# Sums cut into pieces between products, roots taken a tile later, and filler products in TensorE's waits

### What does this kernel compute?

```python
def rmsnorm(x, g):
    x32 = x.astype(jnp.float32)
    y = x32 * lax.rsqrt(jnp.mean(x32 * x32, axis=-1, keepdims=True) + NORM_EPS)
    return (y * g.astype(jnp.float32)).astype(x.dtype)
...
    # retention, the normalisation of each head (4 heads of 512)
    mu = jnp.mean(o, axis=-1, keepdims=True)
    var = jnp.mean(jnp.square(o - mu), axis=-1, keepdims=True)
    o = ((o - mu) * lax.rsqrt(var + NORM_EPS)).reshape(B, S, H * dv).astype(h.dtype)
    return (jax.nn.silu(g) * o) @ w_out
...
    # each layer
    x = x + (1 + gt_m)[:, None, :] * rmsnorm(y, norm_g[l, 1])
    h = adaln_in(x, norm_g[l, 2], sh_f, sc_f)
    y = conv_ffn(h, ffn_w_up[l], ffn_conv_w[l], ffn_conv_b[l], ffn_w_down[l])
    x = x + (1 + gt_f)[:, None, :] * rmsnorm(y, norm_g[l, 3])
```

### What was edited?

The variance sums of a head are no longer one block between two tiles: they are made in four parts among the matmuls of the next head's last tile. The spreading of a head's root moves from behind tile 0 into tile 1 of the next-but-one head, and the vector and scalar work that uses it moves to match. The sums of the first end are placed one by one among the last products. At the ends, fillers are added before and between the last sums, and the later ones are changed from `keep_clock` (a float32 product of 384 columns) to `keep_clock_split` (one pass of 512 columns) in larger numbers. The halo unit gets one filler and the unit behind it four.

```diff
+            def variance_part(h, j):
+                if j == 0:
+                    pe.wait_ge(o_sqd, h + 1)
+                    if h > 0:
+                        pe.wait_ge(o_norm, h)
+                for i in range(4):
+                    last = pe.matmul(bank(7)[0:QB, COLUMNS + j:COLUMNS + j + 1], o_sq[:, i, QB * j:QB * j + QB],
+                                     mean_d[:, 0:1], start=(i == 0), stop=(i == 3))
+                if j == W // QB - 1:
+                    last.then_inc(ms_turned, 1)
+
             def head_variance(h):
-                pe.wait_ge(o_sqd, h + 1)
-                if h > 0:
-                    pe.wait_ge(o_norm, h)
-                mean_columns(o_sq, range(4), bank(7)[:, COLUMNS:]).then_inc(ms_turned, 1)
+                for j in range(W // QB):
+                    variance_part(h, j)
...
+                        if h > 1 and t == 1 and k == 3:
+                            root_spread(W, W // QB, bank(7))
+                        if h > 0 and t == 3 and k % 2 == 0:
+                            variance_part(h - 1, k // 2)
                     last.then_inc(w_done, 1)
-                    if h > 1 and t == 0:
-                        root_spread(W, W // QB, bank(7))
                     if h > 0 and t == 0:
                         head_mean(h - 1)
-                    if h > 0 and t == 2:
-                        head_variance(h - 1)
...
-            def keep_clock_split(n):
+            def keep_clock_split(n, b=5, source=G2):
 
-                w = w_r[:, 0, 0, :]
+                w = source[:, 0, :]
                 for _ in range(n):
-                    pe.matmul(bank(5), w[:, 0:P], w[:, 0:512], start=True, stop=True)
+                    pe.matmul(bank(b), w[:, 0:P], w[:, 0:512], start=True, stop=True)
...
             def last_sums(end):
 
                 n_tok = ENDS[end][3]
                 parts = n_tok // QB
+                source = G if end == 0 else G2
+                keep_clock_split(2, 2, source)
                 pe.wait_ge(y_sqd, KT * end + KT)
                 column_sums(0, sums[:, 0, KT - 1], parts, stop=True).then_inc(ms_turned, 1)
+                keep_clock_split(1, 2, source)
                 pe.wait_ge(y_out, KT * end + KT)
                 column_sums(1, sums[:, 1, KT - 1], parts)
                 pe.wait_ge(xy_set, XY_BEFORE[end] + KT - FOLDED[end])
                 column_sums(2, sums[:, 2, KT - 1], parts, stop=True).then_inc(xy_turned, 1)
+                keep_clock_split(3, 2, source)
                 root_spread(n_tok, parts, bank(6))
-                if end == 2:
-                    keep_clock_split(3)
-                else:
-                    keep_clock(1)
+                keep_clock_split(5, 5, source)
                 root_spread(n_tok, parts, bank(7))
-                if end == 2:
-                    keep_clock_split(12)
-                else:
-                    keep_clock(4)
+                keep_clock_split(12, 5, source)
...
-                    if i == 15 and j == 2:
-                        folded_sums(0)
-                    if i == 15 and j == 6:
-                        next_sums(0)
+                    if i == 15 and 1 <= j < 4:
+                        folded_sums(0, [j - 1])
+                    if i == 15 and 5 <= j:
+                        next_sums(0, [j - 5])
...
+                if s in (HALO_AT, HALO_AT + 1):
+                    keep_clock_split(1 + 3 * (s - HALO_AT), s % 2)
                 pe.wait_ge(sc_prob, s + 1)
...
-                    if h > 1 and t == 1:
-                        gated_hi(h - 2)
                     if h > 0 and t == 1:
                         center_square(h - 1)
+                    if h > 1 and t == 2:
+                        gated_hi(h - 2)
...
+                    if h > 2 and t == 0:
+                        v.wait_ge(r_lo, h - 2)
...
                     if h > 0 and t == 0:
                         center(h - 1)
-                    if h > 1 and t == 0:
+                    if h > 1 and t == 1:
                         normal(h - 2)
-                    if h > 1 and t == 1:
-                        gated_lo(h - 2)
                     if h > 0 and t == 3:
                         deviation(h - 1)
+                    if h > 1 and t == 3:
+                        gated_lo(h - 2)
```

More of the change, by code:

```diff
@@ L767, in column_sums, with folded_sums, next_sums @@
                 return last
-            def folded_sums(end):
+            def folded_sums(end, which=range(3)):
                 parts = ENDS[end][3] // QB
                 pe.wait_ge(sums_set, end + 1)
-                for q in range(3):
+                for q in which:
                     column_sums(q, sums[:, q, 0], parts, start=q < 2)
-            def next_sums(end):
+            def next_sums(end, which=range(3)):
                 parts = ENDS[end][3] // QB
```

### What does the profiler show before the change?

One profiled execution on the slowest core, in us unless ns is written; L12 is line 12 of the kernel. 1 busy time (PEld: TensorE's weight loads), 2 busy tenths in 40 slices (PEclk: granted clock), 3 DMA queues, 4 the chain that ended last, 5 costly groups with the idle time before them and its releaser, 6 DMA issues.

```text
span 886.0 us, 15573 instructions; the slowest of 8 cores (879.0 to 886.0 us)
## 1 busy us (share of the span) xinstructions
PE 831.0 (94%) x6223; PEld 770.8 (87%) x6223; DVE 632.4 (71%) x1057; ACT 380.8 (43%) x701; POOL 117.3 (13%) x127
## 2 busy tenths in 40 slices
PE   4389999999999999999988999999999999999997
PEld 2277998888899999899986999999997878899975
DVE  2885875877957775797876999999876362543377
ACT  2355560313332223334355666665543463333365
POOL 0000000000000000000003555553002100122210
PEclk9699999999999999999998999999998998999999
DMA  8998773345257676977781788887963333488895
GB/s 241 345 307 249 233 218 105 130 141 169 72 193 229 220 240 186 302 258 217 209 295 32 247 272 268 274 272 237 337 235 95 120 120 106 164 265 292 291 308 191
DMA packets 58165, 192.45 MB, mean 217 GB/s; under 512 B 6172, under 2 KB 12653, under 8 KB 57838
## 3 DMA queue, kind: packets, MB, share of 16 engines
q1 hardware_dynamic: 49712, 177.67, 62.0%
q10 hardware_dynamic: 8382, 13.80, 5.4%
HBM read 187.72 MB, written 3.72 MB: 216 GB/s over the span
## 4 chain that ended last, share of the span: by engine, by line
PE 59%; DVE 18%; DMA 9%; issue 7%; ACT 4%; POOL 1%; SPq 1%; ACTq 0%; DVEq 0%; POOLq 0%
PE ps L503 13%; PE ps L504 13%; PE ps L505 13%; PE ps L848 9%; DMA raw<-in_stream 7%; DVE w_split L1434 3%; ACT w_split L1082 2%; DVE raw L1417 2%; PE ps L993 2%; DMA raw_first<-in_stream 2%; PE ps L921 2%; DVE raw_first L1417 1%; PE ps L567 1%; POOL small L1962 1%; PE ps L765 1%
## 5 line engine op out<-in xcount | busy, mean ns | idle before, releaser
L1434 DVE TENSOR_TENSOR w_split<-raw,w_split 128x1024 fp32r<-128x1024 f32 x164 | 208.6, 1277 | 55.0 <-ACT w_split L1082 53.9
L1082 ACT ACTIVATE w_split<-raw 128x1024 fp32r<-128x1024 f32 x164 | 172.5, 1056 | 148.0 <-DMA raw<-in_stream 103.6
L503 PE MATMUL ps<-tokens,w_split 128*128 128x260 f32 (+1 forms) x448 | 146.0, 326 | 13.5 <-DVE tokens L1492 11.5
L505 PE MATMUL ps<-tokens,w_split 128*128 128x260 f32 (+1 forms) x448 | 143.0, 319 | 0.0
L504 PE MATMUL ps<-tokens,w_split 128*128 128x260 f32 (+1 forms) x448 | 142.5, 318 | 0.0
L1417 DVE SCALAR_TENSOR_TENSOR raw<-raw,c_row 128x1024 f32<-128x1024 f32 x96 | 117.0, 1224 | 21.8 <-DMA raw<-in_stream 21.7
L503 PE MATMUL ps<-h_layer,w_split 128*128 128x260 f32 x384 | 110.3, 287 | 4.9 <-POOL h_layer L1998 4.9
L504 PE MATMUL ps<-h_layer,w_split 128*128 128x260 f32 x384 | 108.5, 282 | 0.0
L505 PE MATMUL ps<-h_layer,w_split 128*128 128x260 f32 x384 | 108.5, 282 | 0.0
L503 PEld LDWEIGHTS ps<-tokens,w_split 128*128 128x128 f32 x448 | 86.5, 193 | 22.7 <-issue 11.1
L504 PEld LDWEIGHTS ps<-tokens,w_split 128*128 128x128 f32 x448 | 86.7, 194 | 6.0
(11 more groups left out here) (242 smaller groups left out, 1678.4 us busy)
## 6 DMA issues: line engine op xcount, KB each, us to landing
raw<-in_stream SPq DMA_DIRECT2D x312, 512.0 KB, 5.4
raw_first<-in_stream SPq DMA_DIRECT2D x16, 512.0 KB, 16.6
raw<-in_xt SPq DMA_DIRECT2D x8, 512.0 KB, 5.0
x_keys<-in_x ACTq DMA_DIRECT2D x2, 1528.0 KB, 17.8
gs_dram<-spare ACTq DMA_DIRECT2D x16, 130.0 KB, 4.7
silu_g<-gs_dram ACTq DMA_DIRECT2D x1, 2080.0 KB, 10.5
x_keys<-in_x SPq DMA_DIRECT2D x1, 1040.0 KB, 12.5
qtab<-in_qtab ACTq DMA_DIRECT2D x1, 1040.0 KB, 9.7
```

The source lines that it names most:

```text
L503: pe.matmul(o, wh, xh, start=first, stop=False)
L505: return pe.matmul(o, wl, xh, start=False, stop=last)
L1082: act.activation(split(m)[:, 0, :], landed(act, PLACE[m]), ACT.Copy).then_inc(w_hi, 1)
L1434: v.tensor_tensor(split(m)[:, 1, :], landed(v, PLACE[m]), split(m)[:, 0, :].bitcast(F32), ALU.subtract).then_inc(raw_used, 1)
```

### What were the times without the change?

| | before |
|---|---|
| time, median of 3 | 888.75 us |
| the profiled execution: time / span of its slowest core | 887.88 us / 886.0 us |
| TensorE matmul, weight load busy | 831.0 us (94%), 770.8 us (87%) |
| VectorE / ScalarE / GpSimd busy | 632.4 / 380.8 / 117.3 us |
| TensorE instructions | 6,223 |
| chain that ended last: TensorE / VectorE / DMA / issue | 59% / 18% / 9% / 7% |
| mean granted clock, core 0 | 0.972 |

### What did the forecast say?

TensorE, busy 94% of the span, was taken as the bound. Halo 3.0 x 0.67, first two ends 2.0 x 0.7, third end 0.2 and heads 0.8 gave 4.4 us, so 884.3 us, between 880.8 and 888.2.

### Faster or slower?

The kernel needs nearly the same time, 0.29% more.

The changed kernel takes 892.03 us (median of 6 runs) against 890.03 us for the kernel before (median of 6 runs, of the same chips): a ratio of 1.0029, 95% interval 1.0015 to 1.0043, so 0.29% slower. Medians hold runs in which the cores of a die had a lower clock; the ratio is of undisturbed runs. The execution that was profiled took 892.15 us; its slowest core is now core 7.

The account below looks back on a forecast made before the run.

Parts of the forecast that it names:

- the term for the reordered vector work: In the heads: moving the vector work takes nothing away and shortens no operation, so it was counted at nothing.
- The halo unit: Around the ninth attention unit: if fillers hold the clock, minus 3.0 us after their own cost; two chances in three.
- The ends: Root spreads and last sums at full clock: 1.0 us at each of the first two ends, 0.3 us at the third.
- The heads' variance sums: In the heads: two half-clock stretches after variance sums cost 3.2 us, of which 0.8 us was counted as gain.
- The way to the other side that was named: First two ends: clock falls anyway, 17 fillers delay second spread and first product 1 to 2 us each; 891.5 us.

### Why was the prediction wrong?

The prediction was 884.3 us (faster, between 880.8 and 888.2); measured were 892.03 us against 890.03 us, 0.29% slower. The step that failed is the term for the reordered vector work, which was put at nothing because it "takes nothing away and shortens no operation". No operation changed its length, but the reordering moved one that TensorE waits for, and that alone costs the changed kernel 0.77%.

**The main cause: the low part of head 1's gate comes after the last head tile, and the first output product waits for it.** That product needs the gates of heads 0 and 1, and says so in the code by a wait on the count of low parts. Before, VectorE made the low part of head 1 two tiles before the end of the heads, and TensorE went from the last head tile to the first output product without a gap. The change puts it at the last tile, in VectorE's program order behind the taking of that tile and behind the root of another head. The 3.4 us are a chain that can be added up from the trace: taking the tile 0.5, the root on GpSimd 1.0, the diagonal 0.4, the low part 1.2 us, and the gaps between them. The product starts 3.39 us after the last tile is taken instead of 0.53 us before it, by the mean of the eight cores: 3.9 us. From the taking of the last tile on, TensorE's granted clock is at 0.50, that is 1.2 GHz, for 5.9 us by the mean, against 0.0 us before. Of these, 4.6 us come after the first output product has begun, which is 2.3 us more of lost work. Only 1.2 us of that are still there at the last tile of the first end; TensorE waited 2.2 us for split weights on the way before and 1.2 us after, so part of the lateness falls into waits that were there anyway. Shown by two kernels: the kernel before with the low part alone moved to the last tile took 900.96 us against 891.18 us (ratio 1.0109, 1.0064 to 1.0155); the changed kernel with the low part alone a tile earlier took 887.18 us against 891.18 us (0.9952, 0.9936 to 0.9969), with no half-speed time left between 400 and 430 us. From 1.0029 to 0.9952 the late low part costs the changed kernel 0.77%, some 6.9 us, taken from two comparisons on different chips. In the traces, from the first head tile to the last tile of the first end, it is 125.1 us changed and 119.3 us with the low part a tile earlier, 5.8 us less; where the last 1.1 us go was not followed.

It could have been read from the diff: `gated_lo` goes from tile 1 to tile 3, behind `deviation`, which waits for GpSimd, and the first output product begins with a wait on `r_lo` for 2. The Trainium skill, page "Perfetto Trace Analysis", section "Optimization Strategy", tells to find the gaps of the engine one optimizes for, and what releases it. Here the trace before showed no gap, and the trace after shows one of 3.44 us released by the low part: the same question has to be put to the order after the change, before it runs.

**The halo unit: right in kind, smaller on the mean.** Predicted was 3.0 us with a chance of two in three. All cores hold their clock between 725 and 752 us now (half-speed time 4.7 us by the mean before, none after). On core 0, from the first scores to the last output tile, it is 50.06 us before and 47.25 us after: 2.8 us. By the mean it is 1.8 us, since three of the eight cores had no fall there before. These three took 46.89 us before and take 47.25 or 47.26 us now, so the fillers cost them 0.4 us. The kernel before with these fillers alone came to 47.36 us by the mean, so the gain is theirs.

**The ends: smaller, and the third gives nothing.** Predicted were 1.0 us at each of the first two (counted at 0.7 of that) and 0.2 to 0.3 us at the third. The clock does hold: half-speed time around the first end fell from 6.8 to 0.9 us and around the second from 6.8 to 0.4 us by the mean. But only 0.45 us and 0.8 us are left some products later, as the chain of VectorE, ScalarE and GpSimd is not faster. At the third end the first product starts 1.2 us earlier and the 100th 0.2 us later: on core 0 the chain now runs through VectorE and ScalarE, which make the products' input, up to 769.8 us, where before it ran through the fillers to the first product.

**The heads' variance sums: nothing.** Predicted were 0.8 us from a better clock. Half-speed time between 360 and 400 us is 4.3 us before and 4.7 us after, and from the first to the last head tile it is 61.1 us before and 61.8 us after. Each piece is four sums of single columns, the products around it go on, and the clock falls there all the same on four of the eight cores. One execution says little here: the changed kernel with the low part a tile earlier had no half-speed time in this stretch in one profiled execution and 3.8 us in another. On one chip and with the old order of the vector work, it was 5.6 us with the pieces and 5.4 us with one block.

**The way to the other side that was named was another one.** It was a clock that falls at the ends in spite of 17 fillers, which would then hold up the spread of the second root. (The change puts 23 at each end; six of them stand before the spread of the first root.) On six of the eight cores the clock did not fall at the first end. On core 7 it did, at 476.4 us, and the fillers do delay the second spread: its diagonal was ready at 478.00 us, and it began at 478.74 us. This is the chain of that core, with L530 for the spreads and L768 for the fillers:

```profile
475.98 0.62 PE ps L530 x2
476.60 2.13 PE ps L768 x5
478.74 0.88 PE ps L530 x2
```

Five fillers took 2.13 us, 0.43 us each. The Trainium skill, page "TensorE: Matmul & The Clock Gate", section "Wait — 56ns, not 53.3ns?", gives 426.7 ns from start to start for 512-column matmuls at 1.2 GHz and 215.7 ns at 2.4 GHz; the trace agrees with the first.

Without the late low part the sum would have held in direction and roughly in size: 4.4 us predicted, 4.0 us measured (891.18 less 887.18). The nearness is in part luck: the halo unit gave 1.8 us by the mean where 2.0 were counted, the first two ends 1.3 where 1.4 were, but the heads and the third end gave nothing where 1.0 was counted. By the mean of the eight cores the traced span is 2.9 us shorter than before; it is the slowest core that sets the time.

### What carries over to other kernels?

An operation on an engine with slack may still be what another engine waits for: for each operation that a change moves, look for the next wait on its semaphore, and check it at the last round of the loop, where the next stage begins to use the results. Moving work behind an operation that itself waits (here a root on another engine, 1.0 of the 3.4 us) adds that wait. And a gap of 3 us on TensorE costs more than its length where the clock falls in it, so a gain in clock elsewhere can be given back by one new wait.

### What did the runs show of the hardware?

The clock's fall and the wait of 3.4 us need not go together. In the changed kernel it fell during the wait on five cores (on core 7 at 411.56 us, 2.5 us after the last product, while the next came at 412.52 us), within 0.6 us behind the wait on two, and on one at 402.98 us, before the wait. In the kernel before with the low part late alone, two of the eight cores kept a granted clock of 1.00 through the same wait. Where it fell, it stayed at 0.50 though TensorE was busy again: on core 7 for 5.48 of the 6 us from 412 to 418 us.

Column sums in pieces between full products did not keep the clock up: stretches at 0.50 between 360 and 400 us came to 4.7 us by the mean with the pieces and 4.3 us before, and over the kernels with pieces they ranged from 0.0 to 5.6 us. Fillers of one pass over 512 columns in a wait of about 1 us did: in each of the six kernels that had them no core was at 0.50 around the halo unit, where five of eight were before.

On the chip on which the kernel before took 912.99 us, the clock records have a third value, 0.81, and it comes by pairs of cores: in the changed kernel with the low part a tile earlier for 35.6 us on cores 0 and 1, 149.5 us on 2 and 3, 250.6 us on 4 and 5, and 278.4 us on 6 and 7. The same kernel on another chip (887.18 us) has none of it in its trace.

That the kernel with the low part late alone is 9.8 us longer by the medians, but 6.7 us by the means of its lowest runs and 5.2 us in the stages of one trace, is not explained further.
